# Memory attention in one phase, query rows in PSUM, a complement on VectorE: a two-layer hybrid decoder step on one core

## What was changed

Memory attention: `memory_kv`, `norm_queries`, `memory_attention_samples` and the four head phases become one phase, `memory_middle`, behind the query projection. The cached keys and memory tokens are loaded during the projection (`early`), cached values at the start of the new phase. Prompt tiles are handled in 16 pairs across all heads; each of the first eight pairs has one sample's scores between, and the samples' softmax, values (32 columns wide, four partition groups at once) and the picking of the right rows lie in pairs 9 to 15. First FFN: the page products of VectorE read the query from PSUM, where TensorE spreads it once a sample; VectorE multiplies pages 0 and 1 of four in the first 24 of a sample, GpSimd all others; the weight subtraction is GpSimd's. Stick-breaking: the complement is made by VectorE.

```diff
 def project(..., squares=None, early=()):
                     sp.dma_start(raw[m % 2][:, :, :], tiles[m]).then_inc(s.w_in[m % 2], 16)
...
+                    if m == 1:
+                        for tile, of in early:
+                            sp.dma_start(tile, of).then_inc(s.early, 16)
...
+                if early:
+                    sp.wait_ge(s.early, 16 * len(early))
...
 def score_on_pool(m):
-    return m % 4 != 0
+    return m % 4 >= 2 or m % PAGES >= 24
...
             @block.gpsimd
             def _(pool):
-                if score:
-                    norm_pool(pool, s, room, H)
-                    for m in range(NPAGES):
+                for j in range(NB_FFN):
+                    low(pool, j)
+                    if j == 1:
+                        norm_pool(pool, s, room, H)
+                    for m in pages_of(j - 2) if j >= 2 else ():
                         if score_on_pool(m):
                             query_in(pool, m)
                             page_in(pool, m)
                             pool.tensor_tensor(kring[:, m % KR, :], kring[:, m % KR, :], qrows[:, m // PAGES % 2, :], ALU.mult).then_inc(s.pool_prod, 1)
...
-                        query_in(dve, m)
+                        dve.wait_ge(s.spread_q, b + 1)
                         page_in(dve, m)
-                        dve.tensor_tensor(kring[:, m % KR, :], kring[:, m % KR, :], qrows[:, b % 2, :], ALU.mult).then_inc(s.dve_prod, 1)
+                        row = kring[:, m % KR, :].rearrange("p (n c) -> p n c", n=2)
+                        dve.tensor_tensor(row, ps[:, 6:8, :], row, ALU.mult).then_inc(s.dve_prod, 1)
...
+                def spread(b):
+                    if b:
+                        pe.wait_ge(s.dve_prod, sum(not score_on_pool(x) for x in range(b * PAGES)))
+                    else:
+                        pe.wait_ge(s.short_in, 16)
+                    for n in range(2):
+                        last = pe.matmul(ps[:, 6 + n, :], g.ident[0:NS, b:b + 1].to_broadcast([NS, P]), qshort[:, n * 512:(n + 1) * 512],
+                                         start=True, stop=True)
+                    last.then_inc(s.spread_q, 1)
...
 # memory_middle, TensorE's order (sample_part(u): spread of sample u + 2, later the samples' softmax, values, picking)
+                spread_sample(0)
+                spread_sample(1)
+                scores(0)
+                for u in range(PAIRS + 1):
+                    if u + 1 < PAIRS:
+                        scores(u + 1)
+                    if u < PAIRS:
+                        sample_part(u)
+                        turn(u)
+                    if u:
+                        values(u - 1)
...
 # VectorE's
+                def score_sample(b):
+                    dve.wait_ge(s.s_spread, b + 1)
+                    link(dve.tensor_tensor(prod[:, :, :], ps[:, 6 + b % 2, :].unsqueeze(1).to_broadcast([P, 2, 512]), KA[:, b, :, :], ALU.mult))
+                    link(dve.tensor_reduce(Z[:, :, b * MH:(b + 1) * MH], prod[:, :, :].rearrange("p t (h c) -> p t h c", h=MH), AX.X, ALU.add))
+                    dve.sem_inc(s.s_scored, 1)
+                for u in range(PAIRS + 1):
+                    if u < PAIRS:
+                        dve.wait_ge(s.scored, u + 1)
+                        link(dve.tensor_reduce(stat[:, u % 2, 0:2], score(u), AX.X, ALU.max))
+                        dve.tensor_scalar(stat[:, u % 2, 2:4], stat[:, u % 2, 0:2], -scale, None, ALU.mult).then_inc(s.shift, 1)
+                    if u:
+                        st = stat[:, (u - 1) % 2, :]
+                        dve.wait_ge(s.exped, 2 * u)
+                        link(dve.reciprocal(st[:, 4:6], st[:, 4:6]))
+                        dve.tensor_tensor(probs(u - 1), probs(u - 1), st[:, 4:6].unsqueeze(2).to_broadcast([P, 2, MEM]), ALU.mult).then_inc(s.normed, 1)
+                    if u < NS:
+                        score_sample(u)
...
 # sb_attention, VectorE's cumulate(n)
                     for h in two:
+                        dve.wait_ge(s.z_read[h], Z_BASE[n + 1])
+                        if n:
+                            dve.wait_ge(s.att[h], n)
+                        dve.tensor_scalar(rest[:, h, T - W:T], beta[:, n % 2, h, 0:W], -1.0, 1.0, ALU.mult, ALU.add).then_inc(s.broken[h], 1)
+                    for h in two:
                         dve.wait_ge(s.broken[h], n + 1)
...
 # ScalarE's read_logits(n)
-                    for h in two:
-                        if n:
-                            act.wait_ge(s.att[h], n)
-                        act.wait_ge(s.z_read[h], Z_BASE[n + 1])
-                        act.activation(rest[:, h, T - W:T], beta[:, n % 2, h, 0:W], ACT.Identity, scale=-1.0,
-                                       bias=g.ones[:, 0:1]).then_inc(s.broken[h], 1)
```

More of the change, by code:

```diff
@@ L340, in norm_pool, with project @@
         normed_low(pool, s, room, H, k)
-def project(nc, g, ps, tiles, kt, x, takes, gains=None, split=None, reload=None, spill=None, squares=None):
+def project(nc, g, ps, tiles, kt, x, takes, gains=None, split=None, reload=None, spill=None, squares=None, early=()):
     M = len(tiles)
@@ L354, in project @@
         room = norm_room(nc, mem, NT, squares) if gains is not None else None
-        with phase(nc, ("w_in", 2), "w_high", "w_low", "product", "taken", "x_high", "x_low", "x_back", *NORM) as (s, block):
+        with phase(nc, ("w_in", 2), "w_high", "w_low", "product", "taken", "x_high", "x_low", "x_back", "early", *NORM) as (s, block):
             @block.sync
@@ L1683, in _, with square, square_mem @@
-                for t in range(2):
+                def square(h):
+                    if h >= 2:
+                        act.wait_ge(s.summed, h - 1)
+                    act.activation(work[:, h % 2, :], Q[:, h, :], ACT.Square).then_inc(s.squared, 1)
+                def square_mem(t):
+                    if t:
+                        act.wait_ge(s.m_sums, 1)
+                    act.activation(junk, mt[:, t, :], ACT.Square, accum_out=ss[:, t:t + 1]).then_inc(s.m_sums, 1)
+                square_mem(0)
@@ L1776, in invert @@
+                link = linker(dve, s.steps)
                 def invert(n):
                     dve.reciprocal(rms[:, n * N3:(n + 1) * N3], rms[:, n * N3:(n + 1) * N3]).then_inc(s.inverted, 1)
+                dve.wait_ge(s.m_rms, 1)
+                dve.reciprocal(ss[:, 2:4], ss[:, 2:4]).then_inc(s.m_rstd, 1)
+                dve.wait_ge(s.m_rstd, 1)
+                for t in range(2):
+                    dve.tensor_scalar(mt[:, t, :], mt[:, t, :], ss[:, 2 + t:3 + t], None, ALU.mult).then_inc(s.m_normed, 1)
@@ new lines, in memory_rows @@
+                def memory_rows(n, t, done):
+                    for k in range(DT):
+                        last = pe.matmul(ps[:, 2 * n + t, :], mg[:, k, t * P:(t + 1) * P], W[n][:, k, :], start=k == 0, stop=k == DT - 1)
+                    last.then_inc(done, 1)
+                for h in range(MH):
+                    pe.wait_ge(s.squared, h + 1)
+                    for n in range(3):
+                        last = pe.matmul(ps[32 * h:32 * h + 32, n, 0:N3], g.ones[:, 0:32], work[:, h % 2, n * N3:(n + 1) * N3],
+                                         start=True, stop=True, skip_group_check=True)
+                    last.then_inc(s.summed, 1)
@@ new lines, in turn @@
+                def turn(u):
+                    pe.wait_ge(s.normed, u + 1)
+                    if u >= 2:
+                        pe.wait_ge(s.taken, u - 1)
+                    else:
+                        pe.wait_ge(s.v_taken, 1)
+                    for a in range(2):
+                        for o in range(2):
+                            last = pe.transpose(ps[:, 2 + u % 2, (2 * a + o) * P:(2 * a + o + 1) * P], probs(u)[:, o, a * P:(a + 1) * P], g.ident[:, :])
+                    last.then_inc(s.turned, 1)
@@ new lines, in values @@
+                def values(u):
+                    h, at = u // 4, u % 4
+                    pe.wait_ge(s.taken, u + 1)
+                    if u < 4:
+                        pe.wait_ge(s.scaled, 3 * MH)
+                    elif at % 2 == 0:
+                        pe.wait_ge(s.out, 2 * (h - 1) + at // 2 + 1)
+                    for a in range(2):
+                        last = pe.matmul(ps[:, 4 + at // 2, at % 2 * 256:(at % 2 + 1) * 256], vtok[:, a, h * P:(h + 1) * P],
+                                         pt[:, u % 2, a * 256:(a + 1) * 256], start=a == 0, stop=a == 1)
+                    last.then_inc(s.valued, 1)
```

460 lines of the change are left out of this document (197 added, 263 removed).

## The computation

```python
def memory_kv(mem, g, wk, wv, kn):          # 256 memory tokens of the prompt
    mn = rms_norm(mem, g)
    k = rms_norm((mn @ wk).reshape(b, m, 4, 128), kn)
    v = (mn @ wv).reshape(b, m, 4, 128)
def memory_xattn(h, k, v, wq, qn, wo):      # samples use cached k and v of their own
    q = rms_norm((h @ wq).reshape(b, t, 4, 128), qn)
    s = einsum('bthd,bmhd->bhtm', q, k) * 128 ** -0.5
    return einsum('bhtm,bmhd->bthd', softmax(s), v).reshape(b, t, 512) @ wo
def swiglu(h, w_gate, w_up, w_down):        # hidden width 2816
    return (silu(h @ w_gate) * (h @ w_up)) @ w_down
# stick-breaking: A[t,s] = beta[t,s] * prod over s<j<t of (1 - beta[t,j]), beta = sigmoid(logit)
# a sample's logits go over 4096 cached keys in 32 pages of 128 tokens
```

## The kernel as it stood

| | us |
|---|---|
| median of 3 runs | 4641.93 (4639.61 to 4643.64) |
| the profiled execution | 4639.81 |
| its span | 4637.3 |
| PE busy in the span | 3782.7 (82%) |
| DVE busy | 1976.1 (43%) |
| ACT busy | 1156.1 (25%) |
| POOL busy | 1099.7 (24%) |

### Profiler output for the unedited kernel

The page is one execution under the profiler, slowest core; times in us unless marked ns, Lnnn a source line. Parts: engine busy times, 40 slices in busy tenths (PEclk is TensorE's granted clock), DMA queues, the critical chain, the costliest instruction groups (busy, mean ns, idle before and its releaser), DMA issues. The chain is left out here.

```text
span 4637.3 us, 65254 instructions
## 1 busy us (share of the span) xinstructions
PE 3782.7 (82%) x26984; PEld 3135.5 (68%) x26984; DVE 1976.1 (43%) x2098; ACT 1156.1 (25%) x1707; POOL 1099.7 (24%) x548
## 2 busy tenths in 40 slices
PE   7980666778777789999987975888887778999999
PEld 6970654567456357778776974444484567999998
DVE  2018555452233069999993002555622332111112
ACT  3122222211213021111112113676622132111111
POOL 2213110111100047777772200000011002222221
PEclk8995776778878689999998987999998689999999
DMA  3100000002210946677662113777722201111111
GB/s 113 46 22 5 7 4 6 7 4 74 73 73 18 335 147 222 225 236 234 226 212 86 37 37 132 295 295 271 261 74 73 73 19 46 46 46 46 50 46 60
DMA packets 320308, 496.58 MB, mean 107 GB/s; under 512 B 23958, under 2 KB 214691, under 8 KB 319512
## 3 DMA queue, kind: packets, MB, share of 16 engines
q1 hardware_dynamic: 204928, 423.19, 26.0%
q10 hardware_dynamic: 115096, 69.29, 5.0%
HBM read 465.77 MB, written 26.68 MB: 106 GB/s over the span
## 5 line engine op out<-in xcount | busy, mean ns | idle before, releaser
L597 POOL TENSOR_TENSOR k_ring<-k_ring,query_rows 128x1024 f32<-128x1024 f32 x192 | 566.9, 2976 | 198.0 <-DMA k_ring<-in_cache_sb_k 197.8
L414 POOL TENSOR_TENSOR w_lo<-w_raw,w_hi 128x1024 fp32r<-128x1024 f32 (+1 forms) x78 | 168.3, 2161 | 1387.4 <-ACT w_hi L392 1387.3
L710 PE MATMUL ps<-h_ffn_hi,w_hi 128*128 128x344 f32 (+1 forms) x1760 | 445.6, 351 | 26.5 <-DVE w_lo L561 11.5
L710 PE MATMUL ps<-h_ffn_lo,w_hi 128*128 128x344 f32 (+1 forms) x1760 | 442.6, 349 | 0.0
L710 PE MATMUL ps<-h_ffn_hi,w_lo 128*128 128x344 f32 (+1 forms) x1760 | 441.0, 348 | 0.0
L608 ACT ACTIVATE w_hi<-w_raw 128x1024 fp32r<-128x1024 f32 (+1 forms) x136 | 140.8, 1036 | 1128.3 <-PE ps L710 983.3
L710 PEld LDWEIGHTS ps<-h_ffn_hi,w_hi 128*128 128x128 f32 x1760 | 309.3, 189 | 64.6 <-DVE w_lo L561 17.2
L710 PEld LDWEIGHTS ps<-h_ffn_lo,w_hi 128*128 128x128 f32 x1760 | 312.2, 189 | 28.0
L710 PEld LDWEIGHTS ps<-h_ffn_hi,w_lo 128*128 128x128 f32 x1760 | 309.1, 188 | 27.9
L651 DVE TENSOR_REDUCE cache_logits<-k_ring 128x16 f32<-128x1024 f32 x256 | 296.8, 1216 | 27.9 <-POOL k_ring L597 25.7
L561 POOL TENSOR_TENSOR w_lo<-w_raw,w_hi 128x1024 fp32r<-128x1024 f32 (+1 forms) x68 | 158.5, 2331 | 604.1 <-ACT w_hi L608 604.1
(11 more groups left out here) (498 smaller groups left out, 7169.1 us busy)
## 6 DMA issues: line engine op xcount, KB each, us to landing
k_ring<-in_cache_sb_k SPq DMA_DIRECT2D x256, 512.0 KB, 4.7
v_ring<-in_cache_sb_v SPq DMA_DIRECT2D x256, 512.0 KB, 6.1
w_raw<-in_w_ffn_gate ACTq DMA_DIRECT2D x44, 512.0 KB, 4.0
w_raw<-in_w_ffn_up ACTq DMA_DIRECT2D x44, 512.0 KB, 4.0
w_raw<-in_w_ffn_down ACTq DMA_DIRECT2D x40, 512.0 KB, 3.8
w_raw<-in_w_in_ab SPq DMA_DIRECT2D x22, 512.0 KB, 3.9
ahead_w<-in_w_ffn_gate SPq DMA_DIRECT2D x5, 2048.0 KB, 20.0
ahead_w<-in_w_ffn_up SPq DMA_DIRECT2D x5, 2048.0 KB, 20.0
```

The lines of the kernel that those rows point to most:

```text
L414: pool.tensor_tensor(W[m % 2].lo[:, :, :], raw[m % 2][:, :, :], W[m % 2].hi[:, :, :].bitcast(F32), ALU.subtract).then_inc(s.w_low, 1)
L597: pool.tensor_tensor(kring[:, m % KR, :], kring[:, m % KR, :], qrows[:, m // PAGES % 2, :], ALU.mult).then_inc(s.pool_prod, 1)
L710: last = pe.matmul(ps[:, (q % slots) * nb + n, 0:w], wp, xp[:, n * w:(n + 1) * w], start=k == 0 and a == 0, stop=k == kt - 1 and a == 2)
```

## On the chip

The kernel now needs 4.8% less time.

The changed kernel takes 4416.88 us (median of four runs, 4416.10 to 4419.04) beside 4640.77 us for the kernel before on the same chip: a ratio of 0.9523, 95% interval 0.9511 to 0.9535. That is 224 us faster; the three terms of the forecast add up to 199, and it named 4443 with a range of 4390 to 4495. The profiled execution took 4419.04 us with a span of 4417.3. The mean granted clock is 0.90 (0.88 before).

The account below looks back on a forecast made before the run. Bounds: chains of small steps in memory attention, TensorE and VectorE near full in the first FFN, TensorE's waits in the steps. 4639.8 - 150 - 29 - 20 = 4440.8, said as 4443 since the median is 2.1 higher; range 4390 to 4495.

Parts of the forecast that it names:

- Forecast 75 a layer: Memory attention: one phase of 130 us replaces four of 210, saving 80 a layer, of which 5 are kept back.
- 58 and 3 of filling: New memory phase: the attention loop begins some 58 us after the barrier, and filling it takes 3 us.
- the mis-sized term: Memory attention loop: the eight later pairs, without a sample, take 2.45 us each with hand-overs.
- 13 were put for draining: End of the memory phase: draining 4 us, sample softmax 1.5, sample values 4.6, picking them out 3.
- for engines that miss each other: Memory attention loop: 5 us a layer held back from the gain of 80 for engines out of step.
- The low-clock rival: New memory phase: TensorE runs at a clock of 0.5, costing 14 us a layer, 28 in all: 4471. Chance 0.16.
- the bound was 60: First FFN, upper bound of the gain: all 55 us waited for and 5 of clock, at no cost.
- I gave back 39: First FFN: TensorE's waits for VectorE shrink by 36 us in mid-phase and 3 at the last up block.
- TensorE already bounds the FFN: Rival, first FFN: spreads and four-page blocks take what TensorE saves in waits, so no gain there: 4472. Chance 0.12.
- GpSimd's single queue: Rival, first FFN: the subtraction waits behind page products, blocks take 15 us, FFN 210 longer: 4682. Chance 0.03.
- The 322 us: First FFN: sum for VectorE's 96 page products at 3.35 us each if the query were copied to SBUF.
- that is in the 32.5; I take half of it: Stick-breaking: copies of turned weights no longer stand behind the complement, halving TensorE's 32.5 us wait; with 4 for clock, 20.

Follow-up runs that it names:

- e4: The changed kernel, but in the new memory phase TensorE makes the scores two pairs ahead instead of one: 4401.6 us, ratio 0.947.
- e2: The changed kernel, but VectorE's 96 page products in the first FFN read the query row from SBUF again: 4451.0 us, ratio 0.958.
- e3: The changed kernel, but the weight subtraction of the first FFN is on VectorE again, at its old places: 4425.6 us, ratio 0.953.
- e6: The changed kernel with the old split of page products, one of four on VectorE and the others on GpSimd: 4485.3 us, ratio 0.966.
- e9: The changed kernel with one page product of four on VectorE, but each sample's last eight pages on GpSimd: 4420.5 us, ratio 0.952.
- e5: The changed kernel, but the complement of the stick-breaking steps is on ScalarE again: 4435.1 us, ratio 0.956.
- e8: The changed kernel, but in steps where a sample's softmax starts ScalarE copies the turned weights before its Exp and Ln: 4456.8 us, ratio 0.960.
- e10: The changed kernel with scores two pairs ahead and, in wide steps, a pair of value pages between the turned weights' halves: 4381.7 us, ratio 0.944.

## Review

### Why the prediction was right, and where its terms were not

**Memory attention: right, by errors that cancel.** Forecast 75 a layer, measured 76.8 and 75.3, and a phase of 130 against 130.5. The first maximum comes 57.2 us after the start, where 58 and 3 of filling were forecast. The eight pairs with a sample take 33.0 beside 36, 4.22 each but the first, with VectorE at the work that was summed. The later ones are the mis-sized term: 4.17 instead of 2.45. I compared each engine's own work per pair and took the largest; what sets the pace is the ring over two engines that e4 opened. Eight pairs at 1.72 more are 14 us. Against it, only 7 us follow the last pair's 4.17, where 13 were put for draining and the sample's softmax, values and picking: part of these fit into the idle time of that ring. With the 4 and 3 above this makes up for the 14. Of the 5 us kept back "for engines that miss each other" the phase as a whole shows none; the four old phases take 207.6 by their starts, where the windows of the earlier trace rows add up to 210.0, and so 77 and not 80 were to be had. The early loads cost nothing: the projection lasts 77.4 us beside 77.1, and ScalarE takes the third weight tile at 1211.43 without a wait, after its issue at 1182.75. The low-clock rival falls with 0.96 for the phase and 1.00 for the loop; the late pairs have gaps of 1.6 to 1.8 us in TensorE's work, a third of their time, at a granted clock of 1.00. The Trainium skill (TensorE: Matmul & The Clock Gate, HAM oscillation) tells of a loop in which the idle gaps between bursts brought the clock down each time; these gaps did not.

**First FFN: right mechanism, too small by 26.** Forecast 29, measured 55.5, and the bound was 60. Two terms were mis-sized. The waits: I gave back 39, and over the whole phase TensorE's waits for VectorE fell from 69.5 us (the 55.2 of the earlier trace rows, 8.9 for the norm's reciprocal, 5.4 for its parts) to 14.0 (4.1, 8.3, 1.6), by 55.5. The loss kept back for blocks with four pages on GpSimd did not come. The clock: I put 3, but TensorE is busy 757.7 us before and 757.8 after although 17.6 of spreads were added, so its other records became 17.5 shorter. The seven spreads that I summed cost what was said, 13.8 for 13; the eighth, 3.8, lies under the norm. 55.5 + 17.5 - 17.6 = 55.4, the whole difference. Products at 1.21 instead of 1.2, VectorE at 564 (below 580) and GpSimd at 565 (538) came as worked out. "TensorE already bounds the FFN" falls: the waits were real. "GpSimd's single queue" falls: TensorE waits for no subtraction of weights. The Trainium skill (VectorE: DVE Perf Modes, Rules for kernel authors) offers a copy to SBUF for a matmul result that many instructions read; e2, with the row in SBUF, lost 30 us. The 322 us that the prediction put for the products in that case were wrong all the same: they took 224.

Which part of the edit earned it: the query in PSUM about 30 (e2), the subtraction on GpSimd 5 (e3). These two don't add up to 55; my reading, which no run isolates, is that the parts lean on one another: with VectorE at 770 of 835 every microsecond taken off it counts, with it at 564 few do. And the last eight pages on GpSimd carry 68 (e6, e9): without them the whole FFN gain is gone. The prediction costed the split as a burden on GpSimd and did not ask who waits for VectorE's last product. That was a missed wait, and the change avoided it by luck.

**Steps: too large.** Forecast 20, measured 5.4 in the pair of profiles and about 10 over eleven. In that pair TensorE's idle time fell by 12.5 (83.7 to 71.1), while its records, the same 3424, took 7.2 longer. The step that failed is "that is in the 32.5; I take half of it". The complement is only a small part of that wait, which is two other things. In the changed kernel's timeline 31 of the waits are near 0.3 us, 10 in all: the hand-over of two banks. The other four are 2.7 to 5.2 us, 16 in all, in steps where a sample's softmax starts: ScalarE makes its Exp and Ln with table loads and the next beta ahead of the copy for which TensorE waits. With the complement on ScalarE the same four were 4.0 to 6.0 us, 21 in all, before the change and in e5: moving it took 4.6 off them and a fifth wait of 1.3, most of the 6.4 that the total fell by.

```profile
2734.39 0.63 ACT L2307 ACTIVATE cache_soft<-cache_soft 128x512 f32<-128x512 f32 x1 [7.18 <-DVE cache_soft L2239]
2735.03 1.28 ACT L2309 ACT_TABLE_LOAD   x1
2736.33 0.72 ACT L2309 ACTIVATE cache_soft<-cache_soft,ones 128x512 f32<-128x512 f32 x1
2737.07 1.28 ACT L2284 ACT_TABLE_LOAD   x1
2738.36 0.62 ACT L2284 ACTIVATE beta<-ps,sb_bias 128x128 f32<-128x128 f32 x2
...
2738.88 1.08 ACT L2294 ACTIVATE att_t<-ps 128x512 f32<-128x512 f32 x2
...
2739.62 1.94 PE L2367 MATMUL ps<-ident,beta 128*128 128x128 f32 x8 [5.16 <-ACT att_t L2294]
```

e8 removed the long ones and e10 most of the short ones. So of the move's 9 us of idle time some 6 are this wait. Another 3 are TensorE's waits for the value sums that ScalarE copies, 10.6 us before and in e5 and 7.5 after; smaller ones cancel.

**The sum.** -150, -29 and -20 became -152, -55.5 and -5.4, and -7 elsewhere: 220 between the two profiles (the medians are 224 apart), where 199 were forecast. 26 too little and 15 too much cancel in part, so the total is weaker evidence for the reasoning than it looks.

### What to carry to other kernels

When phases are merged, sum each loop's work per engine, but then write down the ring: which instruction of one engine must wait for the other in program order. If the ring is longer than the fullest engine, one more stage of lead can be worth more than a faster instruction (4.17 to 2.22 us a pair here for one moved call). A single shared buffer that another engine refills needs its last reader done early; give the last items of each round to someone else. And a wait for an engine is charged to the last instruction, not to what the engine did before it: look at the two or three longest single waits in the timeline before giving any back.

### What was not expected of the hardware

A VectorE product of two SBUF operands, 128x1024 f32, takes 1.21 us alone and up to 3.43 beside GpSimd, which in turn takes up to 3.42 instead of 2.34 for its own (e2). The surplus is 2.2 on the one side and 1.08 on the other, near the length of the other engine's instruction, as if they took turns. With one operand in PSUM the product took 1.209 to 1.217 in all 96 cases beside a GpSimd at work. The Trainium skill (GPSIMD Engine Reference, 8. Key points) tells of this contention for VectorE instructions with two SBUF inputs; these runs agree and give its price. In the prediction the 3.35 was read from a row and its cause left open.
